# A hybrid decoder step on one core: narrow experts in plain fp32 with stationary rows, wide experts in three passes over six banks

### What does this kernel compute?

```python
def _moe(h, w_router, b_router, w1, w3, w2):
    logits = h @ w_router + b_router
    top_l, top_e = lax.top_k(logits, 2)
    gates = jax.nn.softmax(top_l, axis=-1)
    # for each expert e, on the tokens xg that chose it:
    out = (jax.nn.silu(xg @ w1[e]) * (xg @ w3[e])) @ w2[e]     # w1, w3: 1024 x 3584; w2: 3584 x 1024
    # summed over a token's two experts, each times its gate
```

### Which lines change?

- Narrow experts run on the fp32 weights as they lie in the ring: no cast and no low part. Their rows (now 64, 32, 32, 64 and 32) are stationary in plain fp32, and up to four matmuls write to different groups of a bank's partitions (128 divided by the rows); the groups are summed when the result is turned.
- Their blocks of w1 and w3 are 512 columns by 512 rows, before mostly 1024 columns by 256 rows.
- Wide experts: w1 and w3 have a bank each instead of two, and high weights by high rows, high by low and low by high are three matmuls of 208 or 176 columns, which add up in the bank. VectorE's sums of halves fall away. w2 follows one group behind instead of two, and each block is cast one ahead.
- The order is narrow, wide 208, narrow, narrow, wide 176, narrow, narrow, 128 rows. Outputs are added in after each of these groups.

The diff, cut to its core:

```diff
-SLOT_ROWS = BIG + (P,) + 4 * (SMALL,)
+SLOT_ROWS = BIG + (P, SMALL, TINY, TINY, TINY)
-SEQUENCE = (("small", 0), ("big", 0), ("small", 1), ("big", 1), ("small", 2), ("large", 0), ("small", 3), ("small", 4))
-BEHIND = 2
+BEHIND = 1
+LITE_ROWS = (SMALL, TINY, TINY, SMALL, TINY)
+LITE_COLS = 512
+DUOS = ((1, 2), (3, 4))
+def duo_units(b):
+    return [("big", b, n) for n in range(ES)] + [("lite", q, n) for q in DUOS[b] for n in range(ES)]
...
+            def lite_unit(q, n):
...
+                w = ring[:, pos_of(place), :]
+                if kind == "w2":
+                    bk = lite_bank(q, "h1")
+                    for t in range(2):
+                        for half in range(2):
+                            group = half if groups == 2 else 2 * half + t
+                            at = (2 * p + t) % 4 * rows
+                            mm = pe.matmul(bk[group * rows:(group + 1) * rows, :], lite_g_of(q, p // 2)[:, at:at + rows],
+                                           w[:, t * D + half * LITE_COLS:t * D + (half + 1) * LITE_COLS],
...
+                else:
+                    bk = lite_bank(q, "h1" if kind == "w1" else "t")
+                    for kk in range(4):
+                        group = kk % groups
+                        mm = pe.matmul(bk[group * rows:(group + 1) * rows, :], lite_x(q)[:, 4 * part + kk, :],
+                                       w[:, kk * LITE_COLS:(kk + 1) * LITE_COLS], start=(part == 0 and kk < groups),
...
             def big_unit(b, n):
...
-                    at = 0 if kind == "w1" else 2
+                    bk = banks[:, 0 if kind == "w1" else 1, :]
                     if j:
-                        pe.wait_ge(ev("big_h1_kept" if kind == "w1" else "big_h3_kept"), count)
+                        pe.wait_ge(ev("big_silu_ready" if kind == "w1" else "big_g_ready"), count)
...
                         for k in range(KC):
-                            pe.matmul(banks[:, at + m, 0:2 * width], hi[:, k, c], x_big[b][:, k, :],
-                                      start=(k == 0), stop=False, skip_group_check=True)
-                            mm = pe.matmul(banks[:, at + m, 0:width], lo[:, k, c], x_big[b][:, k, 0:width],
-                                           start=False, stop=(k == KC - 1), skip_group_check=True)
+                            high, low = x_big[b][:, k, 0:width], x_big[b][:, k, width:2 * width]
+                            for i, (w, x) in enumerate(((hi, high), (hi, low), (lo, high))):
+                                mm = pe.matmul(bk[:, m * width:(m + 1) * width], w[:, k, c], x, start=(k == 0 and i == 0),
+                                               stop=(k == KC - 1 and i == 2), skip_group_check=True)
...
# ScalarE, wide experts
+                        if n + 1 < ES:
+                            cast(("big", b, n + 1))
+                        big_step(b, n)
...
# VectorE, wide experts
+                if kind == "w3":
+                    dve.wait_ge(ev("heavy_used"), heavy_count(("big", b, n)))
+                    dve.wait_ge(ev("big_silu_ready"), count)
...
+                    dve.tensor_tensor(product, big_two(b, big_lit), big_two(b, banks[:, 1, :]), ALU.mult).then_inc(ev("big_g_ready"), 1)
+                    dve.wait_ge(ev("big_g_hi_ready"), count)
...
# the transfers
+                elif STREAM[k - RING][0] == "lite":
+                    sp.wait_ge(ev("lite_used"), lite_count(*STREAM[k - RING][1:]))
                 else:
+                    sp.wait_ge(ev("moe_lo_ready"), heavy_count(STREAM[k - RING]))
+                load(k, fixed_block(u, expert_at[u[:2]]))
```

More of the change, by code:

```diff
@@ L120, with tail_of @@
 BIG_SLOTS = big_slots()
[L121 to L124, removed]
+assert len(BIG_SLOTS) == ES and len(LITE_UNITS) == ES
+LAST_BIG_W3 = BIG_SLOTS.index(("w3", GROUPS - 1))
+Y_BIG_AT, BIG_SCALE_AT = (0, 1), 8
+BIG_X_AT = (14, 16, 18, 20)
+LOADS = [[("lite", 0, n) for n in range(ES)]] + [duo_units(b) for b in range(len(BIG))]
+STEPS = LOADS
+STREAM = [u for units in LOADS for u in units] + [("large", 0, n) for n in range(ES)]
+PLACE = {u: k for k, u in enumerate(STREAM)}
+HEAVY = {u: h for h, u in enumerate(u for u in STREAM if u[0] != "lite")}
+HEAVY_FIRST_LARGE, HEAVY_FIXED = len(BIG) * ES, (len(BIG) + 1) * ES
+FIXED = len(STREAM) // ES
+GATE_ORDER = {("lite", 0): 0, ("lite", 1): 1, ("lite", 2): 2, ("big", 0): 3, ("lite", 3): 4, ("lite", 4): 5, ("big", 1): 6, ("large", 0): 7}
+GATES_OF_GROUP = (1, 4, 7, 8)
+def tail_of(b):
+    steps = STEPS[1 + b]
+    first = max(steps.index(("big", b, LAST_BIG_W3)), steps.index(("lite", DUOS[b][1], LITE_KEEP_GATES_AT)))
+    return [min(first + 1 + i, len(steps) - 1) for i in range(5)]
+TAILS = [tail_of(b) for b in range(len(BIG))]
 AFFINE_AT = 16
@@ L983, in gather, with gather_lite @@
                 return mm
[L985 to L989, removed]
+            def gather_lite(q, bank):
+                rows = LITE_ROWS[q]
+                pe.wait_ge(ev("lite_sel_ready"), q + 1)
+                for k in range(KC):
+                    for s, h in enumerate((h_tok_hi, h_tok_lo)):
+                        for i in range(3):
+                            mm = pe.matmul(bank[:, k * rows:(k + 1) * rows], h[i][:, k * P:(k + 1) * P], sel_l[:, i, 0:rows],
+                                           start=(s == 0 and i == 0), stop=(s == 1 and i == 2), skip_group_check=True)
+                mm.then_inc(ev("lite_x_filled"), 1)
             def gather_big(b, r):
@@ new lines, in turn_lite, with lite_step @@
+            def turn_lite(q, p):
+                rows, bk = LITE_ROWS[q], lite_bank(q, "t")
+                pe.wait_ge(ev("lite_h3_kept"), LITE_CHUNKS * q + p + 1)
+                for h in range(2):
+                    for i in range(4):
+                        mm = pe.matmul(bk[:, (4 * h + i) * rows:(4 * h + i + 1) * rows], lite_rows[:, h, i * P:(i + 1) * P], joint[rows],
+                                       start=True, stop=True)
+                mm.then_inc(ev("lite_turned"), 1)
+            def lite_step(q, n):
+                lite_unit(q, n)
+                if n % 4 == 0 and 0 < n <= LITE_W2:
+                    turn_lite(q, n // 4 - 1)
+                if n == LITE_GATHER_AT and q + 1 < LITES:
+                    pe.wait_ge(ev("lite_g_ready"), LITE_CHUNKS * (q + 1))
+                    gather_lite(q + 1, lite_bank(q, "t"))
+                if n == LITE_GATES_AT:
+                    if q + 1 < LITES:
+                        pe.wait_ge(ev("lite_x_ready"), q + 2)
+                    else:
+                        pe.wait_ge(ev("lite_g_ready"), LITE_CHUNKS * (q + 1))
+                    gate_rows(GATE_ORDER["lite", q] + 1, lite_bank(q, "t"))
@@ L1266, in gather_first, with tail, alone @@
-            def gather_first(s, h, chunks):
-                for k in chunks:
+            def tail(b, part):
+                if part == 0:
+                    big_gate_rows(b)
+                    return
+                if part == 1:
+                    pe.wait_ge(ev("moe_gs_kept"), GATE_ORDER["big", b] + 1)
+                if b + 1 < len(BIG):
+                    gather_big(b + 1, part - 1)
+                elif part <= 2:
+                    gather_large(part - 1)
+            def alone():
+                for _kind, q, n in STEPS[0]:
+                    lite_step(q, n)
+                    if n in BIG_X_AT:
+                        gather_big(0, BIG_X_AT.index(n))
@@ new lines, in duo @@
+            def duo(b):
+                for at, (kind, i, n) in enumerate(STEPS[1 + b]):
+                    if kind == "lite":
+                        lite_step(i, n)
+                    else:
+                        if b == 0 and n == 0:
+                            pe.wait_ge(ev("big_x_ready"), 4)
+                        big_unit(b, n)
+                        if n in Y_BIG_AT:
+                            y_part(b, Y_BIG_AT.index(n))
+                    for part in range(5):
+                        if TAILS[b][part] == at:
+                            tail(b, part)
@@ L1282, in _ @@
-            items(pe, lambda: sequence(small, big, large), large, scatter)
+            gather_first(h_tok_lo, True).then_inc(ev("lite_x_filled"), 1)
+            alone()
+            for b in range(len(BIG)):
+                duo(b)
+            large(0, False)
+            leftovers_of(pe, large, scatter)
             for half in range(2):
@@ L1596, in large, with keep_out, lite_step @@
-            def large(d, w, v, looped, before=None, after=None):
+                act.copy(x_big[b][:, 2 * r:2 * r + 2, :], banks[:, 0:2, 0:2 * BIG[b]]).then_inc(ev("big_x_ready"), 1)
+            def keep_out(group):
+                act.wait_ge(ev("heavy_used"), ES * group)
+                act.copy(out_sb, flat(out_b)).then_inc(ev("moe_out_kept"), 1)
+            def lite_step(q, n):
+                rows = LITE_ROWS[q]
+                h1, t = lite_bank(q, "h1"), lite_bank(q, "t")
+                if n % 4 == 0 and 0 < n <= LITE_W2:
```

(120 more changed lines are left out.)

647 lines of the change are left out of this document (272 added, 375 removed).

### Where does the old version spend its time?

The page is one execution under the profiler, slowest core; times in us unless marked ns, Lnnn a source line. Parts: engine busy times, 40 slices in busy tenths (PEclk is TensorE's granted clock), DMA queues, the critical chain, the costliest instruction groups (busy, mean ns, idle before and its releaser), DMA issues.

```text
span 1817.8 us, 25530 instructions
## 1 busy us (share of the span) xinstructions
PE 1712.3 (94%) x10252; PEld 1445.3 (80%) x10252; DVE 1361.0 (75%) x1525; ACT 1012.6 (56%) x1033; POOL 20.4 (1%) x78
## 2 busy tenths in 40 slices
PE   7989899999899998999999999999999999999995
PEld 4856579999789886798888768999877778777774
DVE  4787465454699669977666798877689888898997
ACT  2333253443536358854443687444477767777883
POOL 1000000000000000000000000000000000000000
PEclk9989899999989989999999999999999999999998
DMA  9677877655832629996666799777689999899992
GB/s 336 216 266 276 299 258 255 212 168 193 257 121 93 235 76 357 394 308 198 207 206 207 261 388 376 240 233 236 226 310 388 385 335 358 325 395 373 394 395 90
DMA packets 237929, 492.88 MB, mean 271 GB/s; under 512 B 9167, under 2 KB 129431, under 8 KB 237790
## 3 DMA queue, kind: packets, MB, share of 16 engines
q1 hardware_dynamic: 236781, 486.94, 75.4%
q0 software_dynamic: 1024, 4.25, 0.7%
HBM read 487.76 MB, written 4.35 MB: 271 GB/s over the span
## 4 chain that ended last, share of the span: by engine, by line
PE 73%; DVE 16%; ACT 6%; issue 2%; DVEq 0%; ACTq 0%
PE banks L581 15%; DVE w_lo L2158 10%; PE banks L1113 10%; PE banks L1236 10%; PE banks L1101 6%; PE banks L1238 4%; PE banks L1203 4%; ACT w_hi L1504 4%; PE banks L1216 4%; PE banks L872 4%; PE banks L1071 3%; PE banks L892 3%; PE banks L981 2%; PE banks L1043 1%; PE banks L637 1%
## 5 line engine op out<-in xcount | busy, mean ns | idle before, releaser
L2158 DVE TENSOR_TENSOR w_lo<-ring,w_hi 128x2048 fp32r<-128x2048 f32 x336 | 761.2, 2288 | 190.9 <-ACT w_hi L1504 190.4
L1504 ACT CAST w_hi<-ring 128x2048 fp32r<-128x2048 f32 x333 | 631.5, 1909 | 365.1 <-PE banks L1238 143.1
L1113 PE MATMUL banks<-w_hi,x_s 128*128 128x512 f32 x560 | 232.4, 415 | 32.4 <-DVE w_lo L2158 31.6
L1236 PE MATMUL banks<-x_all,w_hi 128*128 128x416 f32 (+1 forms) x896 | 259.6, 362 | 0.9 <-DVE w_lo L2158 0.9
L1238 PE MATMUL banks<-x_all,w_lo 128*128 128x208 f32 (+1 forms) x896 | 224.7, 251 | 0.0
L1113 PE MATMUL banks<-w_lo,x_s 128*128 128x512 f32 x560 | 223.5, 399 | 0.0
L1689 DVE TENSOR_TENSOR w_lo<-ring,w_hi 128x1024 fp32r<-128x1024 f32 x124 | 143.8, 1203 | 86.2 <-ACT w_hi L1326 85.3
L581 PE MATMUL banks<-h_hi,w_hi 128*128 128x264 f32 x672 | 197.9, 295 | 3.5 <-DVE arow_sb L1656 1.1
L581 PE MATMUL banks<-h_lo,w_hi 128*128 128x264 f32 x672 | 194.8, 290 | 0.0
L581 PE MATMUL banks<-h_hi,w_lo 128*128 128x264 f32 x672 | 194.7, 290 | 0.0
L1326 ACT CAST w_hi<-ring 128x1024 fp32r<-128x1024 f32 x124 | 121.5, 1032 | 120.8 <-PE banks L581 49.5
(11 more groups left out here) (411 smaller groups left out, 2549.8 us busy)
## 6 DMA issues: line engine op xcount, KB each, us to landing
ring<-in_moe_w_dram SPq DMA_DIRECT2D x336, 1024.0 KB, 7.0
ring<-in_ada_w_dram SPq DMA_DIRECT2D x48, 1024.0 KB, 7.2
ring<-in_ffn_w_dram SPq DMA_DIRECT2D x30, 1024.0 KB, 7.5
ring<-in_attn_w_qkv_dram SPq DMA_DIRECT2D x12, 1024.0 KB, 10.1
ring<-in_conv_w_pw_dram SPq DMA_DIRECT2D x12, 1024.0 KB, 12.2
ring<-in_cache_k_dram SPq DMA_DIRECT2D x16, 512.0 KB, 7.3
ring<-in_cache_v_dram SPq DMA_DIRECT2D x14, 512.0 KB, 6.5
ring<-in_attn_w_o_dram SPq DMA_DIRECT2D x4, 1024.0 KB, 7.5
```

The source lines that it names most:

```text
L1113: mm = pe.matmul(bk[:, b * 512:(b + 1) * 512], x, y, start=(k == 0 and i == 0), stop=(k == KC - 1 and i == len(x_passes(k, hi, lo)) - 1), ...
L1236: pe.matmul(banks[:, at + m, 0:2 * width], hi[:, k, c], x_big[b][:, k, :], start=(k == 0), stop=False, skip_group_check=True)
L1504: act.copy(w_unit(n)[0], ring[:, pos_of(n), :]).then_inc(ev("moe_hi_ready"), 1)
L2158: dve.tensor_tensor(lo, ring[:, pos_of(n), :], hi.bitcast(F32), ALU.subtract).then_inc(ev("moe_lo_ready"), 1)
```

### How long did it take before?

| What | Value |
|---|---|
| Time, median of 3 | 1822.2 us (1820.05 to 1822.72) |
| Profiled execution, span | 1817.8 us |
| TensorE busy | 1712.3 us (94%) |
| VectorE, ScalarE busy | 1361.0 us (75%), 1012.6 us (56%) |
| Moved | 492.88 MB, 271 GB/s over the span |
| L1504, the casts of the experts | 333 of 1909 ns |
| L2158, their subtractions | 336 of 2288 ns |
| Narrow experts | 671 to 787, 1008 to 1125, 1309 to 1437, 1568 to 1683, 1683 to 1791 us |
| Wide experts | 787 to 1008 us (208 rows), 1125 to 1309 us (176 rows) |
| Expert of 128 rows | 1437 to 1568 us |
| Pair of 416 and 208 columns in the first wide expert, start to start | 0.30 us |

### What was predicted before the run?

The prediction took transfers to bind the narrow experts and TensorE the wide ones. It summed 1822 - 57 (narrow experts) + 40 (three passes) + 15 (chain) + 12 (turns) = 1832 us, range 1797 to 1865.

### What happened to the run time?

Slower: a run takes 2.7% more time than it did.

The changed kernel takes 1872.9 us (median of 4 runs, 1868.6 to 1902.4), the kernel before 1822.5 us: a ratio of 1.027, 95% interval 1.0255 to 1.0289. It is 50 us slower. The ratio leaves out the run of 1902.4 us, which lies over 1.5% above the fastest of its kernel.

A forecast was written before the change was run, and what follows sets the result against it.

The forecast's parts named there:

- the split of the wide experts' pair of matmuls into three: Wide experts: three passes take 0.33 us where the pair took 0.30 or 0.27, 448 times each, adding 40 us.
- The narrow experts: Five narrow experts: transfers alone bind at 2.79 us per block, 527 us against 584, a gain of 57 us.
- The turns: At three turns to a cast expert, cast and lowering stand exposed, 4 us each, adding 12 us.
- The chain in the wide experts: Second wide expert: cast one block ahead needs 5.6 us against 4.6 us of w2 matmuls, adding about 15 us.

### Why was the prediction right in direction and wrong in size?

1832 us with a range up to 1865 was predicted, 1872.9 measured; slower was the likelier side at 0.59.

The main cause of the loss is the split of the wide experts' pair of matmuls into three: with this split alone made in the kernel before, it took 1863.4 us instead of 1821.4, 42 us. In the trace, matmuls of 208, 176 and 128 columns all follow each other at 0.112 us, so the third weight load is paid in full although no more columns move. The prediction put this term at 40 us (13 in the 208-row expert, 27 in the other), for this reason. It was right.

That it is the weight load shows elsewhere in the trace: with 8 moving columns and the same clock, a record takes 0.20 us with 128 columns of weights and 0.03 us with 8.

What else was foreseen, against what was found:

- **The narrow experts.** Predicted was a gain of 57 us: 527 us for the five, from transfers of 2.79 us a block, against 584 before. Measured were 530.4 against 569.9, a gain of 39.5 us. Most of the miss is in the 584: they counted the last 12 us of the 176-row expert, whose w2 matmuls run until 1320.8 us and not 1309, as the next narrow expert's. The 527 came close by errors that cancel. 2 KB rows moved at 387 GB/s and not at 370, and 4 KB rows at up to 409; but 204 MB, some 195 blocks, passed in these stretches and not 189; and TensorE had more to do than was taken. The prediction read 24 records of 2.76 us as 24 matmuls and gave a block 0.5 us for 32 rows and 1 us for 64, but a plain fp32 matmul is two records, so it is 1.0 and 1.8 us. With the turning of results and the gathers TensorE was busy for 103.4 of 103.5 us in the first narrow expert, beside a DMA share of 0.99: there the transfers did not bind alone.
- **The turns** from a narrow expert to a cast one (one of the two wide or the 128-row expert). Predicted 4 us each for the first block's cast and its lowering, which is VectorE's subtraction, 12 us in all; 5.07, 4.96 and 4.92 us measured, 15 us.
- **The chain in the wide experts,** by which the cast of the next block waits behind product, copy and subtraction. Predicted 15 us; 8 us of waits in the 176-row expert. With the cast two ahead they went, but the kernel took 1886 us in the median, between 1861 and 1894, and in its trace the clock stayed at half for over 70 us; so what the waits are worth in time was not shown.
- **The clock, missing from the sum.** TensorE stands idle for 5 us at each turn, and the cast expert begins at a granted clock of 0.50, which lasts 5.4, 11.5 and 4.9 us. The first block of the 176-row expert took 10.3 us instead of 5.4. With small matmuls in these 5 us, and nothing else changed, the kernel took 1859.6 us, 13 less.
- **The output sums, missing from the sum.** Adding in the outputs is the same work for TensorE before and after (144 records of 264 columns besides the last sixteen), but the change groups it. Before, each following expert did some 4 us of it (7 behind a wide one), four of the seven times in a narrow expert, where TensorE had time to spare; after, 18.1 us of it stand in the 176-row expert and 17.3 us in the 128-row one, where TensorE sets the pace. That is 14.2 and 13.4 us more. It was read from the traces and not tried alone.
- **The gathers, missing from the sum.** Before, each of the two wide experts and the 128-row one also gathered the next expert's rows, 48 matmuls and 5.5 us each; after, the narrow experts do all of it. That takes 16.5 us off the three, and it too was only read from the traces.

The prediction summed 1822 - 57 + 40 + 15 + 12 = 1832 us. Two steps of it failed. The gain of the narrow experts was put at 57 us and was 39.5. And the sum took it that, besides the three passes, only the waits for cast and lowering fall on TensorE; the terms left out are the clock (11 to 13 us), the output sums (27.6) and the gathers (-16.5). With the terms as found the sum is -39.5 (narrow), +45 (passes by the pitches; 42 when made alone), +15 (turns), +8 (chain), +11 (clock), +27.6 (output sums) and -16.5 (gathers): 51 us, and the eight experts together are 52 us longer in the traces. It holds for each of the three cast experts too. The one with 208 rows lost 13.7 us: 15.7 of passes, 2.7 of clock, less 5.5 of gathers. The one with 176 rows lost 52.9: 29.1 of passes, 14.2 of sums, 8 of waits, 5.8 of clock, less 5.5. The one with 128 rows lost 10.1: 13.4 of sums, 2.4 of clock, less 5.5. That is 12.9, 51.6 and 10.3 us. Of these terms the passes and the clock were tried alone; the others are read from the traces.

And where the expected gain went: with the pairs back and the cast two ahead, the changed kernel took 1819.6 us against 1821.4 (ratio 0.9968 to 1.0018). VectorE was busy for 490 us less than in the kernel before and ScalarE for 394 us less, and that bought nothing. In the narrow experts the DMA share was already 0.92 to 0.99 before, and one after the other they leave TensorE waiting for weights (66 us in the changed kernel) while the wide ones leave transfers at a share of 0.56 to 0.59. Interleaving the same work, block by block, gave 1758.9 us in one run.

### What carries over to other kernels?

Before splitting a matmul that reuses its weights, read the pitch of the shortest matmuls with full weights (0.112 us here): down to it, fewer columns save nothing, and a pass costs a whole weight load. Before taking work off an engine, ask in that stage which of engines and transfers ends last; if it is the transfers, the freed time is only worth something when that stage's transfers can run beside another stage's matmuls. Idle time of TensorE at a turn costs more than its length, through the clock, and by these traces small work moved from a stage with slack to one without is paid there in full. Before pricing a stage, check that its bounds enclose its own last matmuls.

### What did the runs show of the hardware that was not expected?

- After 5 us without matmuls the granted clock was at 0.50 when TensorE began again, also when it had been at 1.00 and busy just before. In the changed kernel it came back after 5.4, 11.5 and 4.9 us behind its three turns, and with the cast two ahead only after 72 us of full work behind the second, at the same place of nearly the same program. The changed kernel's slowest run, 1902 us, had the lowest mean clock of its four, 0.903 against 0.915 to 0.922.
- The pitch of short matmuls followed the columns of their weights, not the columns that move: 0.20 us with 128 and 0.03 us with 8, both at a granted clock of 0.50 with 8 moving columns. With 128 it was 0.112 us at 1.00 and 0.213 us at 0.50.
- Four matmuls of 32 stationary columns in four column groups ran side by side: 0.12 us for each 512-column record, 0.22 with 64 in two groups, 0.48 with the full 128. The gain was about that of the number of groups.
- In the narrow experts of the changed kernel, 2 KB rows moved at 387 GB/s (1120 to 1170 us) and 4 KB rows at 409 (1677 to 1697 us), 5% apart.
